# Up pairs of an MLP: w_hi meets [x_hi|x_lo] as one 512-column operand, VectorE adds the halves, GpSimd makes two weight sums

## The chip, the cores and the metric

The kernel runs on one core of a Trainium2 chip. The metric is the device time of one execution in microseconds (us); lower is better. A profiled execution also leaves a trace of every instruction and transfer, and a page that sums it up.

## What is computed

One layer of a streaming encoder: a normed and modulated hybrid mixer (short convolution branch, recurrent branch, merge gates), then a normed and modulated squared-ReLU MLP. The change lies in the MLP's first product:

```python
def sq_relu_mlp(h, w_up, w_down):
    return jnp.square(jax.nn.relu(h @ w_up)) @ w_down

h = rms_norm(x, g_pre_mlp[l]) * (1.0 + sc_f) + sh_f
y = sq_relu_mlp(h, w_mlp_up[l], w_mlp_down[l])
x = x + gt_f * rms_norm(y, g_post_mlp[l])
```

x is 512 tokens by 1024 features, w_up is 1024 by 4096 and w_down 4096 by 1024, all float32.

## The kernel before

Every float32 operand is split into a high part (`hi`, a copy rounded to the matmul's fp32r format by ScalarE) and a low part (`lo`, the rest, a subtraction by VectorE). A product is then three matmuls, made by `mm3`: l_hi by r_hi, l_hi by r_lo, l_lo by r_hi. Most of the kernel does this with 128x128 weight blocks against 512 tokens.

The MLP's up product has 32 columns of 128 features. Four of them (`NCONV`) are done in the plain way. The other 28 are done as 14 pairs (`NPAIR`), and the products of a pair follow a Strassen-like scheme: tokens are cut into two halves of 256 (`TOK`), the 1024 input features into two halves of four blocks, and the two columns of the pair are the third cut. Seven products (`PRODUCTS`) take the place of eight, each over four blocks with 256 tokens. One pair is therefore 7 x 4 x 3 = 84 matmuls of 256 columns, in the order A11, A12, S2, S1, S3, S4, A22. Here products are counted from 1 to 7 in that order. All 14 pairs run on TensorE without any other work between them (function `pair` in the last part of the listing, through `over_pairs`).

The work around the products of pair n, all in order on each engine's own queue:

- The raw weights of a pair (`up_raw`, four loads of 256 KB) come on SP's queue two pairs ahead, in two buffers; the load of pair n+2 waits until the last split of pair n.
- VectorE makes three weight sums for pair n+1: `sum_13` (1024 wide, L1453), `sum_2` (512 wide, L1458) and `sum_4` (512 wide, L1462).
- ScalarE makes the high parts: `op_hi_a1` (L1023), `op_hi_s21` (L1027, needs sum_2), `op_hi_s34` (L1031, needs sum_4), `op_hi_a22` (L1034). VectorE makes the low parts (L1520, L1525, L1530, L1535). The operands of pair n+1 take the places of pair n's as these are used up: s34 after product 6, a22 after product 7.
- ScalarE copies three 256-wide partial results out of PSUM: p1 after product 1 (`p1_copied`, which product 3 waits for, as it adds to the same bank), u2 after product 3 (which product 5 waits for), p5 after product 4 (which product 6 waits for). VectorE adds to each the bank of another product: c11 after product 2, c22 after product 5 (which product 7 waits for), c12 after product 6.
- The results are squared after a ReLU by ScalarE: `hidden_f1` (L1038, L1040) and `hidden_f2_relu`/`hidden_f2` (L1073, L1075, L1079), for pair n-1 in the course of pair n.

ScalarE's queue in a pair is: op_hi_a22, f1 ReLU, f1 square, p1 copy, op_hi_a1, u2 copy, two f2 ReLUs, p5 copy, op_hi_s21, f2 square, op_hi_s34. VectorE's is: s34 lo, a22 lo, sum_13, sum_2, c11, sum_4, a1 lo, c22, s21 lo, c12.

GpSimd takes no part in the pairs before the change. It prepares the down product: 32 sums of pieces of w_down (`pieces`, 512 KB each) are made in DRAM (`w_dn_sums`) by transfers that add. Each piece is two transfers in strict turn: a start (L732) that copies, and after it has landed an adding transfer (L734), and the next piece's start waits until that has landed:

```python
def sum_piece(n):
    dst, start, more = pieces[n]
    wait(pool, sums_in, sums_count(n))
    pool.dma_start(dst, start).then_inc(sums_in, 16)
    pool.wait_ge(sums_in, sums_count(n) + 16)
    pool.dma_start(dst, more, accum_op=ALU.add).then_inc(sums_in, 16)
```

After the pairs the down product runs in 28 groups `a`, each with two chunks of w_down (`down_hi`, `split_lo_down`) and one quad of hidden values (`hidden_hi`, `hidden_lo`), 24 matmuls of 512 columns each.

Of the kernel before, what the change touches and what calls it, by code (L numbers as in the profile page):

```python
# [5 lines left out]
def hybrid_layer_kernel(nc, x, c, w_mod, b_mod, g_pre_mix, g_post_mix, w_in, conv_a_w, conv_a_b,  # L6
# [69 lines left out]
    with ctx:  # L76
# [32 lines left out]
        def at(name, shape, off, dt=f32):  # L109
# [15 lines left out]
        h2_hi = at("h2_hi", [P, 2, NB, TOK], O_YB, f32r)  # L125
        h2_lo = at("h2_lo", [P, 2, NB, TOK], O_YB + 16 * KIB, f32r)
# [31 lines left out]
            for k, nm in enumerate("xc xc_hi xc_lo c_sb ca r_t i_t t_t a_t q_t".split())]  # L158
# [15 lines left out]
        tx_hi = [at(f"tx_hi{i}", [P, NB // 2, TOK], off, f32r)  # L174
                 for i, off in enumerate((O_HM, O_HM + 4 * KIB, O_MB, O_MB + 8 * KIB))]
        tx_lo = [at(f"tx_lo{i}", [P, NB // 2, TOK], off, f32r)
                 for i, off in enumerate((O_HM + 8 * KIB, O_HM + 12 * KIB, O_MB + 4 * KIB, O_MR))]
# [207 lines left out]
        cf2_relu = sem("cf2_relu")  # L385
# [307 lines left out]
        @block.gpsimd  # L693
        def _(pool):
            nc.gpsimd.memset(ident[:, :], 0.0).then_inc(const_ready, 1)
            pool.wait_ge(const_ready, 1)
            nc.gpsimd.affine_select(out=ident[:, :], in_=ident[:, :], compare_op=ALU.not_equal, fill=1.0,
                                    base=0, pattern=[[-1, P]], channel_multiplier=1).then_inc(const_ready, 1)
            nc.gpsimd.memset(ones[:, :], 1.0).then_inc(const_ready, 1)
            nc.gpsimd.memset(eps_t[:, :], EPS).then_inc(const_ready, 1)  # L700

            def first_units_lo(k):
                pool.wait_ge(w0_hi_ready, k + 1)
                nc.gpsimd.tensor_tensor(w0_lo[:, k % W0_RING, :], raw0[:, k, :],
                                        w0_hi[:, k % W0_RING, :].bitcast(f32), ALU.subtract).then_inc(w0_lo_ready, 1)
# [30 lines left out]
            for i in range(4):  # L736
                pool.wait_ge(unit_done, 4 * NB // 2 + 4 * i)
                nc.gpsimd.memset(modb[:, i * D:(i + 1) * D], 0.0).then_inc(zeromb_ready, 1)
            pool.wait_ge(zeromb_ready, 4)
            pool.dma_start(modb[0:1, :], b_mod[0:1, 2 * D:6 * D]).then_inc(pool_in0, 16)  # L740
            for n in range(len(pieces)):
                sum_piece(n)


        @block.scalar
        def _(act):
# [322 lines left out]
            def hidden_f2_relu(n, b):  # L1069

                act.wait_ge(prod_done, PRODUCTS * n + AFTER_P4)
                wait(act, hid_ready, NCONV + 2 * n)
                A(cf[:, 1, 0:TOK], ps[:, R1[b], 0:TOK], ACT.Relu, scale=-1.0).then_inc(cf2_relu, 1)  # L1073
                act.wait_ge(c22_ready, n + 1)
                A(cf[:, 1, TOK:SEQ], c22_sb[:, :], ACT.Relu, scale=-1.0).then_inc(cf2_relu, 1)  # L1075

            def hidden_f2(n):
                act.wait_ge(cf2_relu, 2 * n + 2)
                A(hid[:, ds(NCONV + 2 * n + 1, 1), :], cf[:, 1:2, :], ACT.Square).then_inc(hid_ready, 1)  # L1079

            def pair(n, b, more):
                first = isinstance(n, int) and n == 0
                wait(act, prod_done, PRODUCTS * n)
                if first:
                    act.wait_ge(unit_done, U_UP + NCONV)
# [4 lines left out]
                wait(act, c11_ready, n)  # L1090
# [41 lines left out]
            hidden_f2_relu(NPAIR - 1, 1)  # L1132
# [56 lines left out]
        def _(dve):  # L1189
# [347 lines left out]

            def pair(n, b, more):
                op_lo_s34(n)
                op_lo_a22(n, b)  # L1540
                if more:
                    dve.wait_ge(wop_lo_ready, SPLITS * n + 3)
                    if isinstance(n, int) and n == 0:
                        dve.wait_ge(b12_free, 1)
                    sum_13(n + 1, 1 - b)
                    sum_2(n + 1, 1 - b)
                dve.wait_ge(prod_done, PRODUCTS * n + AFTER_P2)
                dve.wait_ge(p1_copied, n + 1)
                wait(dve, cf1_relu, n)
                wait(dve, hid_ready, NCONV + 2 * n - 1)  # L1550
                V.tensor_tensor(cf[:, 0, 0:TOK], p1_sb[:, :], ps[:, R3[b], 0:TOK], ALU.add).then_inc(c11_ready, 1)
                if more:
                    sum_4(n + 1, 1 - b)
                    op_lo_a1(n + 1, 1 - b)
                dve.wait_ge(prod_done, PRODUCTS * n + AFTER_P7)
                dve.wait_ge(p5_copied, n + 1)
                wait(dve, cf2_relu, 2 * n)
                V.tensor_tensor(c22_sb[:, :], p5_sb[:, :], ps[:, R1[b], 0:TOK], ALU.add).then_inc(c22_ready, 1)
# [7 lines left out]
                V.tensor_tensor(cf[:, 0, TOK:SEQ], u2_sb[:, :], ps[:, R2[b], 0:TOK], ALU.add).then_inc(c12_ready, 1)  # L1566
# [40 lines left out]
            split_lo_down(1)  # L1607
            hidden_lo(1)
# [59 lines left out]
        def _(pe):  # L1668
# [240 lines left out]
            h11 = h2_hi[:, 0, 0:NB // 2, :], h2_lo[:, 0, 0:NB // 2, :]  # L1909
            h21 = h2_hi[:, 0, NB // 2:NB, :], h2_lo[:, 0, NB // 2:NB, :]  # L1910
            h22 = h2_hi[:, 1, NB // 2:NB, :], h2_lo[:, 1, NB // 2:NB, :]

            def pair(n, b, more):
# [3 lines left out]
                wait(pe, cf2_relu, 2 * n - 3)  # L1917
                product(OP_A11, *h11, R1[b], True, True)
# [3 lines left out]
                product(OP_A12, *h21, R3[b], True, True)  # L1922
# [11 lines left out]
                product(OP_S3, tx_hi[TX3], tx_lo[TX3], R1[b], False, True)  # L1934
                pe.wait_ge(p5_copied, n + 1)
                product(OP_S4, *h22, R2[b], False, True)
# [4 lines left out]
                product(OP_A22, tx_hi[TX4], tx_lo[TX4], R1[b], False, True)  # L1941
# [67 lines left out]
```

## Time and profile before

| | us |
|---|---|
| median of 3 runs (804.44 to 805.31) | 804.97 |
| the profiled execution | 805.0 |
| its span in the trace | 803.4 |
| TensorE matmul busy | 793.8 (99%) |
| VectorE busy | 566.2 (70%) |
| ScalarE busy | 475.8 (59%) |
| GpSimd busy | 81.5 (10%) |

The span runs from the first to the last instruction; 1.6 us of the execution lie outside it. TensorE's rows are of matmuls that overlap in the pipeline, so the distance from start to start, not the length of a row, tells what one costs. The same holds, to a smaller degree, for ScalarE and VectorE, where the next row often begins some 0.08 us before the one ahead has ended.

### The profile page before, as it was taken

Reading aid. Unit: us, or ns where it says so; the run is one execution under the profiler, and the core shown is the slowest. Engines: PE = TensorE matmul, PEld = TensorE weight load, DVE = VectorE, ACT = ScalarE, POOL = GpSimd, SP = SyncE. Lnnn points to the kernel's source line nnn. Section 1 sums busy time; section 2 is a strip of 40 time slices with the busy share of each in tenths; the row PEclk is TensorE's granted clock in tenths of the full one; section 3 lists DMA queues with packets and bytes.
Section 4 is the critical chain, followed back from the end, with each engine's and each line's share of the span. In section 5 each row is a group of like instructions: output and inputs, shape, how many; then the busy total and the mean of one; then the engine's idle time right before and its main releaser. Section 6 shows DMA issues by size and latency. Waiting matters only on the chain.

```text
span 803.4 us, 12177 instructions
## 1 busy us (share of the span) xinstructions
PE 793.8 (99%) x4196; PEld 686.3 (85%) x4196; DVE 566.2 (70%) x714; ACT 475.8 (59%) x682; POOL 81.5 (10%) x94
## 2 busy tenths in 40 slices
PE   8999999999999999999999999999999999999996
PEld 8888788888888888888888889999999988888885
DVE  4776666666676556555587479877777598887778
ACT  6457777766664434444233566666666665555654
POOL 1540000001111011111111111101110000000000
PEclk8999999999999999999999999999999999999999
DMA  9961433327589999999977866778775495665502
GB/s 321 347 178 36 111 112 111 111 85 207 141 222 320 265 244 290 261 277 265 274 195 234 211 136 153 164 203 195 176 196 139 142 364 186 199 197 181 199 1 104
DMA packets 150949, 155.73 MB, mean 194 GB/s; under 512 B 5868, under 2 KB 118660, under 8 KB 150660
## 3 DMA queue, kind: packets, MB, share of 16 engines
q1 hardware_dynamic: 139300, 121.71, 49.2%
q0 software_dynamic: 11552, 33.57, 19.6%
q8 instruction: 20, 0.33, 0.2%
q14 instruction: 13, 0.11, 0.0%
q10 hardware_dynamic: 64, 0.02, 0.0%
HBM read 153.18 MB, written 35.65 MB: 235 GB/s over the span
## 4 chain that ended last, share of the span: by engine, by line
PE 97%; DVE 1%; DMA 0%; issue 0%; ACT 0%; ACTq 0%; DVEq 0%
PE ps L446 31%; PE ps L448 31%; PE ps L447 31%; PE ps L1684 1%; DVE xs L1631 1%; PE ps L1705 0%; DMA erows<-in_b_mod_dram 0%; DVE y L1621 0%; PE ps L1849 0%; PE ps L1692 0%; PE ps L1718 0%; DVE w_lo L1570 0%; PE ps L1822 0%; PE ps L1821 0%; PE ps L1731 0%
## 5 line engine op out<-in xcount | busy, mean ns | idle before, releaser
L446 PE MATMUL ps<-ht_hi,w_hi 128*128 128x512 f32 x448 | 175.5, 392 | 0.0
L447 PE MATMUL ps<-ht_lo,w_hi 128*128 128x512 f32 x448 | 174.7, 390 | 0.0
L448 PE MATMUL ps<-ht_hi,w_lo 128*128 128x512 f32 x448 | 174.5, 390 | 0.0
L1197 DVE TENSOR_TENSOR w_lo<-raw,w_hi 128x1024 fp32r<-128x1024 f32 x68 | 82.9, 1223 | 53.0 <-ACT w_hi L756 52.2
L446 PEld LDWEIGHTS ps<-ht_hi,w_hi 128*128 128x128 f32 x448 | 84.4, 188 | 18.6 <-issue 1.0
L448 PEld LDWEIGHTS ps<-ht_hi,w_lo 128*128 128x128 f32 x448 | 84.2, 188 | 17.8
L447 PEld LDWEIGHTS ps<-ht_lo,w_hi 128*128 128x128 f32 x448 | 84.2, 188 | 17.4
L756 ACT ACTIVATE w_hi<-raw 128x1024 fp32r<-128x1024 f32 x68 | 71.1, 1051 | 36.3 <-PE ps L448 24.5
L446 PE MATMUL ps<-w_hi,hd_hi 128*128 128x512 f32 x224 | 87.3, 390 | 0.0
L448 PE MATMUL ps<-w_hi,hd_lo 128*128 128x512 f32 x224 | 87.2, 389 | 0.0
L447 PE MATMUL ps<-w_lo,hd_hi 128*128 128x512 f32 x224 | 87.2, 389 | 0.0
L446 PE MATMUL ps<-tx_hi,wop_hi 128*128 128x256 f32 x224 | 63.4, 283 | 0.0
L447 PE MATMUL ps<-tx_lo,wop_hi 128*128 128x256 f32 x224 | 63.4, 283 | 0.0
L448 PE MATMUL ps<-tx_hi,wop_lo 128*128 128x256 f32 x224 | 63.4, 283 | 0.0
L1055 ACT ACTIVATE hd_hi<-hid 128x1024 fp32r<-128x1024 f32 x28 | 29.7, 1060 | 54.1 <-PE ps L448 54.1
L1575 DVE TENSOR_TENSOR hd_lo<-hid,hd_hi 128x1024 fp32r<-128x1024 f32 x28 | 34.3, 1225 | 27.0 <-ACT hd_hi L1055 27.0
L446 PEld LDWEIGHTS ps<-w_hi,hd_hi 128*128 128x128 f32 x224 | 42.0, 188 | 9.0 <-DVE w_lo L1570 0.2
L447 PEld LDWEIGHTS ps<-w_lo,hd_hi 128*128 128x128 f32 x224 | 42.0, 188 | 8.7
L448 PEld LDWEIGHTS ps<-w_hi,hd_lo 128*128 128x128 f32 x224 | 42.0, 188 | 8.7
L734 POOL DMA_DIRECT2D w_dn_sums<-in_w_mlp_down_dram x32 | 33.3, 1040 | 155.9 <-DMA w_dn_sums<-w_dn_sums 78.1
L1387 DVE SCALAR_TENSOR_TENSOR modb<-modraw,c_act,modb 128x512 f32 (+1 forms) x64 | 47.9, 748 | 1.4 <-DMA modraw<-in_w_mod_dram 0.2
L446 PE MATMUL ps<-h_hi,wop_hi 128*128 128x256 f32 x168 | 47.5, 283 | 0.0
(255 smaller groups left out, 1716.3 us busy)
## 6 DMA issues: line engine op xcount, KB each, us to landing
raw<-in_w_in_dram SPq DMA_DIRECT2D x48, 512.0 KB, 5.4
w_dn_sums<-in_w_mlp_down_dram POOLq DMA_DIRECT2D x48, 512.0 KB, 6.4
modraw<-in_w_mod_dram SPq DMA_DIRECT2D x32, 512.0 KB, 5.7
up_raw<-in_w_mlp_up_dram SPq DMA_DIRECT2D x56, 256.0 KB, 5.0
raw_y<-w_dn_sums SPq DMA_DIRECT2D x24, 512.0 KB, 4.2
mod_raw<-in_w_mod_dram SPq DMA_DIRECT2D x32, 256.0 KB, 7.3
w_dn_sums<-w_dn_sums POOLq DMA_DIRECT2D x16, 512.0 KB, 4.9
raw<-in_w_mlp_down_dram SPq DMA_DIRECT2D x12, 512.0 KB, 4.8
```

Source lines behind the costliest of these rows:

```text
L446: nc.tensor.matmul(dst, l_hi, r_hi, start=first, stop=False, skip_group_check=chained)
L447: nc.tensor.matmul(dst, l_hi, r_lo, start=False, stop=False, skip_group_check=chained)
L448: return nc.tensor.matmul(dst, l_lo, r_hi, start=False, stop=last, skip_group_check=chained)
L734: pool.dma_start(dst, more, accum_op=ALU.add).then_inc(sums_in, 16)
L756: A(w_hi[:, slot, :], raw[:, slot, :], ACT.Copy).then_inc(w_hi_ready, 1)
L1055: A(hd_hi[:, a % 2, :, :], hid_part(upper, late, g), ACT.Copy).then_inc(hd_hi_ready, 1)
L1197: V.tensor_tensor(w_lo[:, slot, :], raw[:, slot, :], f(w_hi[:, slot, :]), ALU.subtract).then_inc(w_lo_ready, 1)
L1387: V.scalar_tensor_tensor(modb[:, ds(n * HALF, HALF)], modraw[:, j % 2, a, :], c_act[:, 2 * j + a:2 * j + a + 1], modb[:, ds(n * HALF, HALF ...
L1575: V.tensor_tensor(hd_lo[:, a % 2, :, :], hid_part(*HD_PART[p], g), f(hd_hi[:, a % 2, :, :]), ALU.subtract).then_inc(hd_lo_ready, 1)
L1631: V.scalar_tensor_tensor(xs[:, t, cs], y2[:, t % 2, cs], stat[:, t:t + 1], xs[:, t, cs], ALU.mult, ALU.add).then_inc(z_out, 1)
L1684: nc.tensor.transpose(dst, ident[:, :], ident[:, :])
```

## The change

TensorE: the two matmuls of `mm3` that share w_hi become one with 512 moving columns, of which 256 are x_hi and 256 are x_lo; they land in the two halves of the bank. The third matmul (w_lo by x_hi, 256 columns) adds to the first half. The operands x_hi and x_lo are laid out so that one access pattern covers both.

As each bank now holds two halves that must still be added, the copies p1, u2 and p5 and VectorE's c11, c22 and c12 become 512 wide, ScalarE copies the fourth result too (`c21_copy`), and VectorE adds the halves of each of the four results with a 256-wide add (`whole`, `c21_whole`). The two 256-wide f2 ReLUs become one of 512.

GpSimd: the first 21 of the 32 pieces are issued as before. Then GpSimd goes pair by pair: for n from 0 to 10 it issues piece 21+n, and in between it makes sum_2 and sum_4 of pair n+1, which VectorE no longer makes.

```diff
-            for n in range(len(pieces)):
+            EARLY_SUMS = 21
+            for n in range(EARLY_SUMS):
                 sum_piece(n)
+
+            for n in range(NPAIR):
+                b, piece = n % 2, EARLY_SUMS + n
+                if piece < len(pieces):
+                    dst, start, more = pieces[piece]
+                    pool.wait_ge(sums_in, sums_count(piece))
+                    pool.dma_start(dst, start).then_inc(sums_in, 16)
+                if n + 1 < NPAIR:
+                    raw_b = up_raw[:, 1 - b]
+                    pool.wait_ge(sums_ready, 3 * n + 4)
+                    nc.gpsimd.tensor_tensor(sums21(n + 1)[:, 0, :], sums21(n + 1)[:, 1, :], raw_b[:, 2, :],
+                                            ALU.add).then_inc(sums_ready, 1)
+                if piece < len(pieces):
+                    pool.wait_ge(sums_in, sums_count(piece) + 16)
+                    pool.dma_start(dst, more, accum_op=ALU.add).then_inc(sums_in, 16)
+                if n + 1 < NPAIR:
+                    pool.wait_ge(sums_ready, 3 * n + 5)
+                    nc.gpsimd.tensor_tensor(sums34(n + 1)[:, 1, :], sums21(n + 1)[:, 0, :], raw_b[:, 3, :],
+                                            ALU.add).then_inc(sums_ready, 1)
...
+            def c21_copy(n, b):
+                wait(act, cf2_sum, 2 * n)
+                A(c21_sb[:, :], ps[:, R1[b], :], ACT.Copy).then_inc(c21_copied, 1)
...
+                if i == RING - 1:
+                    act.wait_ge(cf1_sum, 2 * NPAIR - 1)
+                    act.wait_ge(cf2_sum, 2 * NPAIR)
                 A(w_hi[:, i % RING, :], down_raw[i % RAW_SLOTS], ACT.Copy).then_inc(w_hi_ready, 1)
...
                 wait(act, prod_done, PRODUCTS * n)
+                if not first:
+                    c21_copy(n - 1, 1 - b)
                 if first:
                     act.wait_ge(unit_done, U_UP + NCONV)
                 op_hi_a22(n, b)
...
-                A(p1_sb[:, :], ps[:, R1[b], 0:TOK], ACT.Copy).then_inc(p1_copied, 1)
+                A(p1_sb[:, :], ps[:, R1[b], :], ACT.Copy).then_inc(p1_copied, 1)
...
+            def whole(dst, parts, semaphore):
+                V.tensor_tensor(dst, parts[:, 0:TOK], parts[:, TOK:2 * TOK], ALU.add).then_inc(semaphore, 1)
...
                     sum_13(n + 1, 1 - b)
-                    sum_2(n + 1, 1 - b)
+                if not first:
+                    c21_whole(n - 1)
                 dve.wait_ge(prod_done, PRODUCTS * n + AFTER_P2)
                 dve.wait_ge(p1_copied, n + 1)
-                wait(dve, cf1_relu, n)
-                wait(dve, hid_ready, NCONV + 2 * n - 1)
-                V.tensor_tensor(cf[:, 0, 0:TOK], p1_sb[:, :], ps[:, R3[b], 0:TOK], ALU.add).then_inc(c11_ready, 1)
+                V.tensor_tensor(p1_sb[:, :], p1_sb[:, :], ps[:, R3[b], :], ALU.add).then_inc(c11_ready, 1)
                 if more:
-                    sum_4(n + 1, 1 - b)
                     op_lo_a1(n + 1, 1 - b)
...
+                whole(cf[:, 0, 0:TOK], p1_sb, cf1_sum)
...
+                whole(cf[:, 1, TOK:SEQ], p5_sb, cf2_sum)
+                dve.wait_ge(c12_ready, n + 1)
+                whole(cf[:, 0, TOK:SEQ], u2_sb, cf1_sum)
...
             split_lo_down(1)
+            c21_whole(NPAIR - 1)
             hidden_lo(1)
...
-            def product(op, x_hi, x_lo, bank, opens, closes):
+            def product(op, x, bank, opens, closes):
                 for k in range(NB // 2):
                     cs = slice(k * P, (k + 1) * P)
-                    last = mm3(ps[:, bank, 0:TOK], wop_hi[:, op, cs], wop_lo[:, op, cs], x_hi[:, k, :], x_lo[:, k, :],
-                               opens and k == 0, closes and k == NB // 2 - 1, True)
+                    nc.tensor.matmul(ps[:, bank, :].rearrange("p (a n) -> p a n", a=2), wop_hi[:, op, cs], x[:, :, k, :],
+                                     start=opens and k == 0, stop=False, skip_group_check=True)
+                    last = nc.tensor.matmul(ps[:, bank, 0:TOK], wop_lo[:, op, cs], x[:, 0, k, :],
+                                            start=False, stop=closes and k == NB // 2 - 1, skip_group_check=True)
                 last.then_inc(prod_done, 1)
```

## Rows read from the trace of the kernel before

**Rows 1.** The page's chain that ended last, by engine, share of the span.

```profile
PE 97%; DVE 1%; DMA 0%; issue 0%; ACT 0%; ACTq 0%; DVEq 0%
```

**Rows 2.** Timeline of TensorE: start, length, instruction; first and last matmul of the pairs.

```profile
503.38 0.28 PE L446 MATMUL ps<-h_hi,wop_hi 128*128 128x256 f32 x1
...
644.41 0.28 PE L448 MATMUL ps<-tx_hi,wop_lo 128*128 128x256 f32 x1
```

**Rows 3.** Timeline of TensorE in the down product: thirteen matmuls, first and last.

```profile
670.00 0.39 PE L446 MATMUL ps<-w_hi,hd_hi 128*128 128x512 f32 x1
...
672.72 0.39 PE L446 MATMUL ps<-w_hi,hd_hi 128*128 128x512 f32 x1
```

**Rows 4.** Busy time of PE, PEld, DVE, ACT, POOL in the pairs, clock, DMA.

```profile
503.34:644.46 141.12, 141.12 (x1178) 141.12 (x1176) 105.21 (x137) 97.58 (x167) 13.08 (x17) 1.00 0.70 178
```

**Rows 5.** Waits in the pairs: waiter, releaser, total us, times, longest.

```profile
POOL w_dn_sums L732 <- DMA w_dn_sums<-in_w_mlp_down_dram: 51.0, 8, 8.2
```

**Rows 6.** Timeline of ScalarE across the start of a pair.

```profile
562.73 1.06 ACT L1031 ACTIVATE wop_hi<-sums 128x1024 fp32r<-128x1024 f32 x1 [1.11 <-PE ps L448]
564.09 0.63 ACT L1034 ACTIVATE wop_hi<-up_raw 128x512 fp32r<-128x512 f32 x1 [0.30 <-PE ps L448]
564.63 0.62 ACT L1038 ACTIVATE cf<-cf 128x512 f32<-128x512 f32 x1
565.41 0.63 ACT L1040 ACTIVATE hid<-cf 128x512 f32 x1 [0.16 <-ACT cf L1038]
565.95 0.37 ACT L1093 ACTIVATE p_sb<-ps 128x256 f32<-128x256 f32 x1
```

**Rows 7.** ScalarE reading 512 columns of PSUM: least, median, greatest ns.

```profile
L1012 ACT ACTIVATE relu_t<-ps x4: 572/575/597, 494.9 to 504.1; 128x512 f32<-128x512 f32 x4
```

**Rows 8.** Timeline of VectorE in a pair.

```profile
571.29 0.42 DVE L1558 TENSOR_TENSOR c_sb<-p_sb,ps 128x256 f32<-128x256 f32 x1 [1.71 <-PE ps L448]
571.63 1.22 DVE L1525 TENSOR_TENSOR wop_lo<-sums,wop_hi 128x1024 fp32r<-128x1024 f32 x1
...
575.04 0.69 DVE L1535 TENSOR_TENSOR wop_lo<-up_raw,wop_hi 128x512 fp32r<-128x512 f32 x1
```

**Rows 9.** Timeline of GpSimd: starts (L732) and adding transfers (L734) of w_down pieces.

```profile
465.59 1.04 POOL L734 DMA_DIRECT2D w_dn_sums<-in_w_mlp_down_dram  x1 [4.05 <-DMA w_dn_sums<-in_w_mlp_down_dram]
472.05 0.68 POOL L732 DMA_DIRECT2D w_dn_sums<-in_w_mlp_down_dram  x1 [5.42 <-DMA w_dn_sums<-in_w_mlp_down_dram]
476.40 1.03 POOL L734 DMA_DIRECT2D w_dn_sums<-in_w_mlp_down_dram  x1 [3.68 <-DMA w_dn_sums<-in_w_mlp_down_dram]
...
502.93 1.03 POOL L734 DMA_DIRECT2D w_dn_sums<-in_w_mlp_down_dram  x1 [3.68 <-DMA w_dn_sums<-in_w_mlp_down_dram]
...
527.25 1.04 POOL L734 DMA_DIRECT2D w_dn_sums<-in_w_mlp_down_dram  x1 [5.39 <-DMA w_dn_sums<-w_dn_sums]
536.50 0.52 POOL L732 DMA_DIRECT2D w_dn_sums<-w_dn_sums  x1 [8.20 <-DMA w_dn_sums<-in_w_mlp_down_dram]
...
603.27 1.03 POOL L734 DMA_DIRECT2D w_dn_sums<-in_w_mlp_down_dram  x1 [5.36 <-DMA w_dn_sums<-w_dn_sums]
```

**Rows 10.** Timeline of SP's queue: loads of raw weights.

```profile
525.50 2.36 SPq L655 DMA_DIRECT2D up_raw<-in_w_mlp_up_dram  x4
```

**Rows 11.** Timeline of VectorE in the first pair: the 1024-wide sum of pair 1.

```profile
506.49 1.22 DVE L1453 TENSOR_TENSOR sums<-up_raw 128x1024 f32<-128x1024 f32 x1
```

**Rows 12.** GpSimd's two-input operations of 512 elements in the whole span: count, busy, mean ns.

```profile
L709 POOL TENSOR_TENSOR ht_lo<-xnt,ht_hi 128x512 fp32r<-128x512 f32 x7 | 9.1, 1297 | 11.5 <-ACT ht_hi L788 11.3
```

**Rows 13.** Timeline of VectorE early in the kernel, an operation of 8 elements.

```profile
51.48 1.77 DVE L1223 SCALAR_TENSOR_TENSOR sp<-sp 128x8 f32<-128x8 f32 x1
53.29 0.17 DVE L1225 TENSOR_SCALAR sp<-cols 128x8 f32<-128x8 f32 x1
```

**Rows 14.** Timeline of GpSimd at the same time.

```profile
51.38 1.85 POOL L704 TENSOR_TENSOR w_lo<-raw,w_hi 128x768 fp32r<-128x768 f32 x1
```

**Rows 15.** Timeline of VectorE behind the last pair: splits of chunks 2 and 3.

```profile
648.20 2.35 DVE L1570 TENSOR_TENSOR w_lo<-raw,w_hi 128x1024 fp32r<-128x1024 f32 x2
```

More of the change, by code:

```diff
@@ L173, in hybrid_layer_kernel @@
         tx = at("tx", [P, 4, NB // 2 * TOK], O_HT + 16 * KIB)
[L174 to L177, printed above, removed]
+        tx01 = at("tx01", [P, 2, 2, NB // 2, TOK], O_HM, f32r)
+        tx2 = at("tx2", [P, 2, NB // 2, TOK], O_MB, f32r)
+        tx3 = at("tx3", [P, 3, NB // 2, TOK], O_MB + 8 * KIB, f32r)
+        tx_both = [tx01[:, :, 0], tx01[:, :, 1], tx2[:, :], tx3[:, 0::2]]
+        tx_hi = [part[:, 0] for part in tx_both]
+        tx_lo = [part[:, 1] for part in tx_both]
         wop_hi = at("wop_hi", [P, PRODUCTS, QUAD], O_RING, f32r)
@@ L384, in hybrid_layer_kernel @@
         cf1_relu = sem("cf1_relu")
-        cf2_relu = sem("cf2_relu")
+        cf1_sum = sem("cf1_sum")
+        cf2_sum = sem("cf2_sum")
+        c21_copied = sem("c21_copied")
         hid_ready = sem("hid_ready")
@@ L1067, in down_copy, with hidden_f2_relu @@
                 A(dst[:, tb, :], ps[:, D_BANK[p] + tb, :], ACT.Copy).then_inc(d_copied, 1)
[L1069 to L1075, printed above, removed]
+            def hidden_f2_relu(n):
+                act.wait_ge(cf2_sum, 2 * n + 2)
+                A(cf[:, 1, :], cf[:, 1, :], ACT.Relu, scale=-1.0).then_inc(cf1_relu, 1)
             def hidden_f2(n):
-                act.wait_ge(cf2_relu, 2 * n + 2)
+                act.wait_ge(cf1_relu, 2 * n + 2)
                 A(hid[:, ds(NCONV + 2 * n + 1, 1), :], cf[:, 1:2, :], ACT.Square).then_inc(hid_ready, 1)
@@ L1131, in _ @@
             down_hi(2)
-            hidden_f2_relu(NPAIR - 1, 1)
+            act.wait_ge(prod_done, PRODUCTS * NPAIR)
+            c21_copy(NPAIR - 1, 1)
+            hidden_f2_relu(NPAIR - 1)
             down_hi(3)
@@ L1536, in op_lo_a22, with c21_whole @@
                                 ALU.subtract).then_inc(wop_lo_ready, 1)
+            def whole(dst, parts, semaphore):
+                V.tensor_tensor(dst, parts[:, 0:TOK], parts[:, TOK:2 * TOK], ALU.add).then_inc(semaphore, 1)
+            def c21_whole(n):
+                dve.wait_ge(c21_copied, n + 1)
+                wait(dve, hid_ready, NCONV + 2 * n if not isinstance(n, int) or n else 0)
+                whole(cf[:, 1, 0:TOK], c21_sb, cf2_sum)
             def pair(n, b, more):
+                first = isinstance(n, int) and n == 0
                 op_lo_s34(n)
@@ L1542, in pair @@
                     dve.wait_ge(wop_lo_ready, SPLITS * n + 3)
-                    if isinstance(n, int) and n == 0:
+                    if first:
                         dve.wait_ge(b12_free, 1)
                     sum_13(n + 1, 1 - b)
-                    sum_2(n + 1, 1 - b)
+                if not first:
+                    c21_whole(n - 1)
                 dve.wait_ge(prod_done, PRODUCTS * n + AFTER_P2)
                 dve.wait_ge(p1_copied, n + 1)
-                wait(dve, cf1_relu, n)
-                wait(dve, hid_ready, NCONV + 2 * n - 1)
-                V.tensor_tensor(cf[:, 0, 0:TOK], p1_sb[:, :], ps[:, R3[b], 0:TOK], ALU.add).then_inc(c11_ready, 1)
+                V.tensor_tensor(p1_sb[:, :], p1_sb[:, :], ps[:, R3[b], :], ALU.add).then_inc(c11_ready, 1)
                 if more:
-                    sum_4(n + 1, 1 - b)
                     op_lo_a1(n + 1, 1 - b)
+                dve.wait_ge(c11_ready, n + 1)
+                if not first:
+                    dve.wait_ge(hid_ready, NCONV + 2 * n - 1)
+                whole(cf[:, 0, 0:TOK], p1_sb, cf1_sum)
                 dve.wait_ge(prod_done, PRODUCTS * n + AFTER_P7)
                 dve.wait_ge(p5_copied, n + 1)
-                wait(dve, cf2_relu, 2 * n)
-                V.tensor_tensor(c22_sb[:, :], p5_sb[:, :], ps[:, R1[b], 0:TOK], ALU.add).then_inc(c22_ready, 1)
+                V.tensor_tensor(p5_sb[:, :], p5_sb[:, :], ps[:, R1[b], :], ALU.add).then_inc(c22_ready, 1)
                 if more:
@@ L1565, in pair @@
                 dve.wait_ge(u2_copied, n + 1)
-                V.tensor_tensor(cf[:, 0, TOK:SEQ], u2_sb[:, :], ps[:, R2[b], 0:TOK], ALU.add).then_inc(c12_ready, 1)
+                V.tensor_tensor(u2_sb[:, :], u2_sb[:, :], ps[:, R2[b], :], ALU.add).then_inc(c12_ready, 1)
+                dve.wait_ge(c22_ready, n + 1)
+                if not first:
+                    dve.wait_ge(hid_ready, NCONV + 2 * n)
+                whole(cf[:, 1, TOK:SEQ], p5_sb, cf2_sum)
+                dve.wait_ge(c12_ready, n + 1)
+                whole(cf[:, 0, TOK:SEQ], u2_sb, cf1_sum)
             def split_lo_down(i):
@@ L1916, in pair @@
                 pe.wait_ge(wop_lo_ready, SPLITS * n + 1)
-                wait(pe, cf2_relu, 2 * n - 3)
-                product(OP_A11, *h11, R1[b], True, True)
+                wait(pe, c21_copied, n - 1)
+                product(OP_A11, h11, R1[b], True, True)
                 if isinstance(n, int) and n == 1:
@@ L1921, in pair @@
                 wait(pe, c11_ready, n - 1)
-                product(OP_A12, *h21, R3[b], True, True)
+                product(OP_A12, h21, R3[b], True, True)
                 pe.wait_ge(wop_lo_ready, SPLITS * n + 2)
@@ L1933, in pair @@
                     pe.wait_ge(tx_lo_ready, 3)
-                product(OP_S3, tx_hi[TX3], tx_lo[TX3], R1[b], False, True)
+                product(OP_S3, tx_both[TX3], R1[b], False, True)
                 pe.wait_ge(p5_copied, n + 1)
-                product(OP_S4, *h22, R2[b], False, True)
+                product(OP_S4, h22, R2[b], False, True)
                 pe.wait_ge(wop_lo_ready, SPLITS * n + 4)
@@ L1940, in pair @@
                     pe.wait_ge(tx_lo_ready, 4)
-                product(OP_A22, tx_hi[TX4], tx_lo[TX4], R1[b], False, True)
+                product(OP_A22, tx_both[TX4], R1[b], False, True)
             over_pairs(pe, pair)
```

42 lines of the change are left out of this document (21 added, 21 removed).

## The prediction

> **What bounds the kernel now.** I read the page's chain first: TensorE is 97% of it [rows 1], so a microsecond saved or lost on TensorE's path is one in the time. Then TensorE's timeline in the pairs. The first matmul starts at 503.38, the last at 644.41 plus a step [rows 2]: 141.15 us for 14 x 84 = 1176 matmuls, 120.0 ns each and 10.08 us a pair, with no gap. In the down product twelve steps of 512 columns take 2.72 us, 226.7 ns each [rows 3]. Twice the columns cost 106.7 ns more, so a matmul carries about 13.3 ns that do not depend on its columns. The busy times of the stage tell the slack around it: per pair VectorE 7.52 of 10.08 us and ScalarE 6.97 [rows 4], and TensorE waits for neither. The waits of the stage show the one long thing in it: GpSimd sits 51.0 us in 8 waits for an adding transfer to land [rows 5]. Today nobody waits for GpSimd there. That row is the key to this change.
>
> **The change on TensorE.** Per weight block 3 x 120.0 = 360.0 ns become 226.7 + 120.0 = 346.7. Over 14 x 7 x 4 = 392 blocks that is -5.2 us; a product becomes 1.387 us and a pair 9.71. A moving operand in two runs of 256 is not in the trace; I price it at nothing, as each matmul reads runs of at least 256 columns today, and the bound above is that the joined matmul saves nothing, 240 ns for it, which is the old 10.08.
>
> **ScalarE, in front of product 3.** Product 3 waits for the p1 copy. Today ScalarE starts a22 about 0.2 us after a pair ends and gets to p1 at 565.95 to 566.32 [rows 6], 2.46 us into the pair, where product 3 starts at 2.88. Now c21_copy stands in front, and p1 is 512 wide. A 512-wide read of PSUM is 0.575 us [rows 7]. The chain is 0.2 + c21 0.55 + a22 0.54 + ReLU 0.78 + square 0.54 (start-to-start distances of rows 6) + p1 0.575 = 3.2 us, and two products are now 2.77. So TensorE stalls 0.4 us in each pair, and a pair is 10.15 us, no shorter than before. The u2 and p5 copies (+0.2 us each) stay in front of products 5 and 6 by about 0.5 us, and one ReLU of 512 for two of 256 is no loss.
>
> **VectorE.** Away go sum_2 and sum_4, each of a22 lo's size (0.69 long, less 0.08 of overlap, 0.61). Three PSUM adds grow from 0.34 to about 0.61 and four 256-wide adds of halves come, 0.34 each by the nearest start-to-start distance [rows 8]: -1.22 + 0.81 + 1.36 = +0.95, so 8.5 us a pair. By itself that fits.
>
> **GpSimd's sums hold VectorE up.** A two-input operation of 512 elements takes GpSimd 1.30 us [rows 12]. While one of 768 ran from 51.38 to 53.23 [rows 14], VectorE's two-input operation of 8 elements, begun at 51.48, took 1.77 us until 53.25, where the next small one took 0.17 [rows 13]. The two exclude one another. So two sums a pair hold VectorE for up to 2.6 us: 8.5 + 2.6 = 11.1 us a pair, already more than 10.08. Bounds: 8.5 if they fall into VectorE's idle time, 11.1 if never; as VectorE would be busy nearly without a break, I take 11.1 for a pair whose sums come undelayed.
>
> The Trainium skill ("SBUF — State Buffer", the section on the shared port) says the same as a rule: VectorE with two SBUF inputs and a GpSimd operation that reads SBUF lock one port pair for a whole instruction. The trace agrees, with the 1.77 us row.
>
> **GpSimd's queue ties the sums to the transfers.** This is the largest term. In GpSimd's in-order loop sum_4 of pair n+1 stands behind the adding transfer of piece 21+n, that behind the landing of its start, and that behind the landing of the piece before's adding transfer. Call A(n) the time at which the adding transfer of piece 21+n is issued. From A(n-1) to A(n) the loop needs one landing of each kind; sum_2 lies in the flight of the start, and sum_4 in that of the adding transfer. What does a round cost? From 502.93 to 603.27 there are eight rounds, 12.54 us each; the least round of all is 465.59 to 476.40, 10.81 us [rows 9]. All are longer than a pair. Before the change this cost nothing, since nothing in the pairs waited for it and the sums in DRAM are only wanted in the down product. Now the pairs wait for it.
>
> I take 12.1 us a round. The adding transfer issued at 527.25 held its successor back for 9.25 us [rows 9]; raw loads had been issued from 525.50 to 527.86 [rows 10]. In the new order they follow a22 lo, some 5.4 us after A(n-1) (2.4 to sum_4's end, 3.0 for s34, c21, a22 and its low part), miss most of the adding transfer and share the engines with the start.
>
> When does it begin? sum_13 of pair 1 ends at 507.71 [rows 11]; sum_2 on GpSimd ends at 509.05. The start of piece 21 landed long before (GpSimd issues it at 472.05 [rows 9] and then stands still for 35 us). So A(0) = 509.05, sum_4 of pair 1 is done at 511.4, just in time for s34 after product 6 of pair 0. A(10) = 509.05 + 10 x 12.1 = 630.05, for the last of the eleven pieces.
>
> What waits for sum_4 of pair n+1: op_hi_s34, the last of ScalarE's operations in pair n. Behind it on ScalarE's queue stand c21_copy, a22, the f1 ReLU and square and the p1 copy of pair n+1, and for p1 product 3 of pair n+1. (The s34 operand itself is wanted by product 5 only; its queue is what bites first.) From sum_4's end to product 3: s34 1.06 + 0.55 + 0.54 + 0.78 + 0.54 + 0.575, about 4.0 us. So the pairs go at the transfers' pace, 12.1 us, with TensorE standing 2.4 us in front of product 3 of each. VectorE (11.1) has room in that; a22 lo, late too, only delays raw loads that are wanted a pair later.
>
> The sum, against the profiled execution (805.0, which is the median's 804.97):
> - A(10) 630.05, adding transfer issued 1.04, sum_4 of pair 11 1.30 and 0.1 of latency: 632.5
> - ScalarE's chain to product 3 of pair 11: 4.0; products 3 to 7: 6.93: 643.4
> - pair 12, with VectorE held: 11.1; pair 13, without sums: 10.15: 664.65
> - the pairs ended at 644.53 before: +20.1.
>
> **Behind the pairs.** Chunk 3's low part was done at 650.55 [rows 15]; its first use is six matmuls into group 1 (about 644.6 + 30 x 0.227 = 651.4). VectorE now has c12 +0.27 and three adds of 0.34 in front: 651.85, a stall of 0.4 us, once. ScalarE's chunk 3 waits for the same adds. The down product is otherwise the same, and its sums are ready at about 637, before the first is loaded.
>
> Total: 805.0 + 20.1 + 0.4 = 825.5.
>
> **Rivals.**
> - *The transfers keep pace and VectorE with the held port sets it.* 13 pairs at 11.1: +13.3, less 0.3 in the last, 818. For it: nothing but that fewer raw loads per microsecond compete; against it: no round was ever under 10.81. The Trainium skill ("DMA: Bandwidth & Descriptors", anatomy of a GpSimd transfer) gives 2.0 us plus the bytes over 436 GB/s, an estimated 3.2 us for 512 KB and so some 6.4 us for the two in turn. If that held here, this rival or the next would be true; the rounds of rows 9 say twice that. 0.10
> - *Neither binds, only the p1 copy does.* 14 x (10.15 - 10.08) + 0.4 = +1.4: 806.4. It needs rounds below 10 us and sums in VectorE's idle time. 0.03
> - *Faster: TensorE's saving arrives whole.* -5.2 + 0.4: 800.2. Its place is ScalarE's chain in front of product 3; it decides if that chain is at most 2.77 us instead of 3.2 and GpSimd's round under 9.7. For it: there are idle gaps of 1.1 and 0.3 us on ScalarE around the pair's start; against it: both lie in front of waits for products, not for ScalarE. 0.06
> - *TensorE's clock falls in the stalls.* The granted clock is 1.00 throughout the pairs, with no gap [rows 4]; 2.4 us of standing in each 12.1 is new. At half the clock a pair's 9.71 us grow by half of the time spent so, which costs nothing until they exceed 12.1, that is until 4.8 us of a pair are at 1.2 GHz. If 7 us of each of ten were: +1.1 each, 837. 0.06
> - *The rounds are as long as the worst stretch, 13.5 us.* A(10) = 644: 839.5. 0.05
> - The forecast, rounds of 11 to 13.2 us: 814.5 to 836.5. 0.70
>
> The range 812 to 838 takes in the forecast's own and the first rival. A change of 0.2% (1.6 us) is about what a measurement of this kernel can tell from none. Faster: 0.06. Within 0.2%: the p1 rival, 0.03. Slower: 0.91.
>
> **What would show it.** GpSimd's timeline: waits of 4 to 8 us in front of both transfers with the sums between them, A to A about 12 us from 509 to 630. TensorE: starts of w_hi matmuls 227 ns and of w_lo 120 ns apart; gaps of about 2.4 us in front of every third product from pair 2 to 11, released by ScalarE's p1 copy, itself behind s34 that waits for GpSimd; gaps of 0.4 us in pair 13. VectorE: two-input rows of 1.5 to 2.5 us beside GpSimd's sums. The pairs should take 161 us, the rest of the kernel what it did. Wrong it would be if rounds are shorter than any seen (then look at the transfers' landing times with the pieces 22 to 24 gone from 480 to 503), or if the last sums land so late that the chain of pairs 1 to 3 differs.

## The result and the profile after

The changed kernel takes 831.5 us (median of 4 runs, 826.5 to 835.4) against 805.1 before: a ratio of 1.0325, 95% interval 1.0261 to 1.0388. The forecast was 825.5, range 812 to 838. Its profiled execution took 829.06 us with a span of 827.4, 24.0 over the profiled span before; the sums below are made against that one, so they account for 3.5 of the 6.0 us by which the median lies above the forecast.

The page's chain that ended last, by engine, answers to [rows 1]:

```profile
PE 78%; DMA 12%; DVE 3%; ACT 3%; issue 2%; POOL 0%; SPq 0%; DVEq 0%; ACTq 0%
```

Transfers, 0% of the chain before, are 12% of it, and the page's next line names `w_dn_sums`, the sums of w_down that nobody waited for.

Timeline of GpSimd in the pairs (L754 start of a piece, L758 sum_2, L762 adding transfer, L765 sum_4); it answers to [rows 9]:

```profile
507.91 1.28 POOL L758 TENSOR_TENSOR sums<-sums,up_raw 128x512 f32<-128x512 f32 x1 [33.48 <-DVE sums L1485]
509.15 1.04 POOL L762 DMA_DIRECT2D w_dn_sums<-in_w_mlp_down_dram  x1
509.76 1.76 POOL L765 TENSOR_TENSOR sums<-sums,up_raw 128x512 f32<-128x512 f32 x1
517.20 0.69 POOL L754 DMA_DIRECT2D w_dn_sums<-in_w_mlp_down_dram  x1 [5.68 <-DMA w_dn_sums<-in_w_mlp_down_dram]
517.80 1.43 POOL L758 TENSOR_TENSOR sums<-sums,up_raw 128x512 f32<-128x512 f32 x1
524.16 1.07 POOL L762 DMA_DIRECT2D w_dn_sums<-in_w_mlp_down_dram  x1 [4.94 <-DMA w_dn_sums<-in_w_mlp_down_dram]
524.76 1.80 POOL L765 TENSOR_TENSOR sums<-sums,up_raw 128x512 f32<-128x512 f32 x1
...
632.94 1.05 POOL L762 DMA_DIRECT2D w_dn_sums<-in_w_mlp_down_dram  x1 [1.84 <-DMA w_dn_sums<-w_dn_sums]
633.57 1.74 POOL L765 TENSOR_TENSOR sums<-sums,up_raw 128x512 f32<-128x512 f32 x1
```

GpSimd stands 33.48 us in front of the first sum, then each round has one wait in front of a start and one in front of an adding transfer. From 509.15 to 632.94 are ten rounds, 12.38 us each.

How one late sum reaches TensorE shows in ScalarE's timeline across the start of pair 2, counted from 0 (to be read beside [rows 6]):

```profile
526.66 1.06 ACT L1055 ACTIVATE wop_hi<-sums 128x1024 fp32r<-128x1024 f32 x1 [4.41 <-POOL sums L765]
527.62 0.58 ACT L1062 ACTIVATE c_sb<-ps 128x512 f32<-128x512 f32 x1
528.10 0.62 ACT L1058 ACTIVATE wop_hi<-up_raw 128x512 fp32r<-128x512 f32 x1
528.62 0.62 ACT L1066 ACTIVATE cf<-cf 128x512 f32<-128x512 f32 x1
529.38 0.63 ACT L1068 ACTIVATE hid<-cf 128x512 f32 x1
529.92 0.58 ACT L1123 ACTIVATE p_sb<-ps 128x512 f32<-128x512 f32 x1
```

and in TensorE's at the same place:

```profile
526.57 0.39 PE L1954 MATMUL ps<-h,wop_hi 128*128 128x512 f32 x1
526.80 0.28 PE L1956 MATMUL ps<-h,wop_lo 128*128 128x256 f32 x1
530.55 0.60 PE L1954 MATMUL ps<-tx,wop_hi 128*128 128x512 f32 x1 [3.47 <-ACT p_sb L1123]
530.95 0.42 PE L1956 MATMUL ps<-tx,wop_lo 128*128 128x256 f32 x1
531.17 0.63 PE L1954 MATMUL ps<-tx,wop_hi 128*128 128x512 f32 x1
```

sum_4 ends at 526.56, ScalarE has stood 4.41 us for it and starts s34 at 526.66; the four operations that stand behind s34 on its queue push the p1 copy to 530.50, and product 3 of pair 2 starts there. From the matmuls before the gap one also reads the new steps: 526.57 to 526.80, 0.23 us for the joined one, 0.12 for the other. The last rows show 0.62 for a block (530.55 to 531.17) that takes 0.346 otherwise. The granted clock of the stretches from 526 to 530 and 530 to 534 tells why:

```profile
526.00:530.00 4.00, 1.08 (x7) 0.68 (x5) 2.25 (x3) 3.20 (x6) 0.56 (x1) 1.00 0.84 126
530.00:534.00 4.00, 3.45 (x11) 2.96 (x12) 4.00 (x4) 2.12 (x5) 2.01 (x2) 0.60 0.76 206
```

After 3.47 us without a matmul the clock was granted at 0.60 on average, which is mostly its lower level of 1.2 GHz. That happened in three of the fourteen pairs.

The waits in the pairs, longest in total first, answer to [rows 5]:

```profile
POOL sums L758 <- DVE sums L1485: 47.7, 7, 33.5
POOL w_dn_sums L754 <- DMA w_dn_sums<-in_w_mlp_down_dram: 43.1, 10, 5.7
POOL w_dn_sums L762 <- DMA w_dn_sums<-w_dn_sums: 25.5, 8, 4.3
ACT wop_hi L1055 <- POOL sums L765: 25.3, 10, 4.4
PEld ps L1954 <- ACT p_sb L1123: 20.3, 10, 3.8
PE ps L1954 <- ACT p_sb L1123: 17.2, 11, 3.5
```

That is the chain link by link: landings, GpSimd, ScalarE's s34 ten times, TensorE eleven times through the p1 copy. The pairs as a whole, beside [rows 4]:

```profile
503.49:667.20 163.71, 145.97 (x786) 123.37 (x784) 141.37 (x164) 109.96 (x167) 53.70 (x47) 0.97 0.66 165
```

They end at 667.2 instead of 644.5, +22.7; the rest behind them takes 160.2 instead of 158.9, +1.3. Together they are the 24.0.

### The profile page after: what moved, and what is told of

Its sections match the earlier page's. It is cut to its first block, busy times and chain, and to the rows that moved or that the text cites. A ratio compares the mean times of both kernels' runs of the same rounds, so it can differ in the third digit from the quotient of the medians.

```text
span 827.4 us, 11450 instructions
## 1 busy us (share of the span) xinstructions
PE 798.5 (97%) x3804; PEld 668.5 (81%) x3804; DVE 604.1 (73%) x744; ACT 489.3 (59%) x682; POOL 118.2 (14%) x120
## 4 chain that ended last, share of the span: by engine, by line
PE 78%; DMA 12%; DVE 3%; ACT 3%; issue 2%; POOL 0%; SPq 0%; DVEq 0%; ACTq 0%
PE ps L450 24%; PE ps L452 24%; PE ps L451 24%; DMA w_dn_sums<-in_w_mlp_down_dram 8%; DMA w_dn_sums<-w_dn_sums 4%; PE ps L1954 2%; PE ps L1956 1%; DMA mod_raw<-in_w_mod_dram 1%; DVE xs L1680 1%; PE ps L1754 1%; DVE y L1670 0%; PE ps L1898 0%; ACT p_sb L1123 0%; DVE w_lo L1618 0%; ACT tx L1042 0%
## 5 line engine op out<-in xcount | busy, mean ns | idle before, releaser
L1954 PE MATMUL ps<-tx,wop_hi 128*128 128x512 f32 x224 | 85.6, 419 | 17.7 <-ACT p_sb L1123 17.2
L1954 PEld LDWEIGHTS ps<-tx,wop_hi 128*128 128x128 f32 x224 | 44.3, 198 | 32.6 <-ACT p_sb L1123 20.3
L1956 PE MATMUL ps<-tx,wop_lo 128*128 128x256 f32 x224 | 64.9, 290 | 0.0
L1954 PE MATMUL ps<-h,wop_hi 128*128 128x512 f32 x168 | 60.3, 397 | 0.0
L1956 PE MATMUL ps<-h,wop_lo 128*128 128x256 f32 x168 | 47.1, 280 | 0.0
```

What stands on the lines that cost most here:

```text
L1954: nc.tensor.matmul(ps[:, bank, :].rearrange("p (a n) -> p a n", a=2), wop_hi[:, op, cs], x[:, :, k, :], start=opens and k == 0, stop=False ...
L1956: last = nc.tensor.matmul(ps[:, bank, 0:TOK], wop_lo[:, op, cs], x[:, 0, k, :], start=False, stop=closes and k == NB // 2 - 1, skip_group_ ...
```

## The experiments

Each is timed against the kernel before on the same chip; the ratio's 95% interval is in brackets. The experiments ran on four chips (e1 to e4, e5 to e8, e9 and e10, e11), where the kernel before took 805.3, 805.3, 805.6 and 805.4 us, so small differences between them are read from the ratios. "Pair" is the distance of the starts of two pairs on TensorE's timeline.

### e1_vector_sums: GpSimd's part taken back

```diff
-            for n in range(EARLY_SUMS):
+            for n in range(len(pieces)):
                 sum_piece(n)
-            for n in range(NPAIR):
-                b, piece = n % 2, EARLY_SUMS + n
...
...
                     sum_13(n + 1, 1 - b)
+                    sum_2(n + 1, 1 - b)
...
                 if more:
+                    sum_4(n + 1, 1 - b)
                     op_lo_a1(n + 1, 1 - b)
```

> The changed kernel with sum_2 and sum_4 back on VectorE and GpSimd's 32 pieces as before; TensorE's joined matmuls, the wide copies and the adds of halves stay. My theory (GpSimd's sums tied to the transfers cost nearly all): the pairs come down from about 161 us to 14 x 10.15 = 142, the kernel to 806 (804 to 808). Rival (the wide copies and halves adds are too much for VectorE): VectorE has 8.5 + 1.2 = 9.7 us of work in a pair, and if that becomes the pace with its waits the pairs take 11 us, 154 in all, 818.

Measured: 809.1 us, 1.0049 (1.0032 to 1.0066). Of the 26 us, 22 are gone with GpSimd's part. The stall in front of product 3 is there in every pair. ScalarE's timeline and TensorE's, where it ends:

```profile
576.60 0.60 ACT L1042 ACTIVATE c_sb<-ps 128x512 f32<-128x512 f32 x1 [0.28 <-PE ps L1938]
577.10 0.62 ACT L1038 ACTIVATE wop_hi<-up_raw 128x512 fp32r<-128x512 f32 x1
577.62 0.62 ACT L1046 ACTIVATE cf<-cf 128x512 f32<-128x512 f32 x1
578.37 0.63 ACT L1048 ACTIVATE hid<-cf 128x512 f32 x1
578.91 0.58 ACT L1103 ACTIVATE p_sb<-ps 128x512 f32<-128x512 f32 x1
```

```profile
579.11 0.28 PE L1938 MATMUL ps<-h,wop_lo 128*128 128x256 f32 x1
579.54 0.50 PE L1936 MATMUL ps<-tx,wop_hi 128*128 128x512 f32 x1 [0.16 <-ACT p_sb L1103]
579.88 0.28 PE L1938 MATMUL ps<-tx,wop_lo 128*128 128x256 f32 x1
```

The p1 copy ends at 579.49 and product 3 starts at 579.54, 0.31 us later than the step of 0.12 would have it; other pairs show 0.3 to 0.46. The first block behind the stall costs another 0.1, and in most pairs a product takes 1.415 instead of 1.387. Pair: 10.35 (forecast 10.15), and the median lies 1 us above the 804 to 808 that were expected. The rival's 11 us did not come.

### e2_sums_alone: GpSimd's part alone

The kernel before with the loop over pairs on GpSimd and without VectorE's sum_2 and sum_4, nothing else.

> The kernel before with nothing but GpSimd's part of the change: 21 pieces ahead, then piece and sums in turn, pair by pair. My theory: ten rounds of 12.4 us from 509 set the pace, though TensorE, ScalarE's copies and VectorE's adds are the old ones: 822 to 832. Rival (the joined matmul and its halves cost most): 805 to 810.

Measured: 836.2 us, 1.0391 (1.0372 to 1.0410). GpSimd's part alone costs at least as much as the whole change, and more than the 822 to 832 expected; the two intervals overlap a little. Its adding transfers are issued from 509.56 to 640.91, ten rounds of 13.14 us, 7.6 us more in all than in the changed kernel. The pace is that of the rounds with the old matmuls too; why they are longer here, no run tells. Pair 12, the last in which GpSimd makes sums and with no piece tied to it, took 10.08 us, as before the change: at that pace the held port cost nothing.

### e3_untied and e4_narrow: the sums kept on GpSimd, the landings out of their way

```diff
-            EARLY_SUMS = 21
+            EARLY_SUMS = 24
...
+            def transfer(t):
+                dst, start, more = pieces[t // 2]
+                pool.wait_ge(sums_in, 16 * t)
+                if t % 2 == 0:
+                    pool.dma_start(dst, start).then_inc(sums_in, 16)
+                else:
+                    pool.dma_start(dst, more, accum_op=ALU.add).then_inc(sums_in, 16)
...
                     pool.wait_ge(sums_ready, 3 * n + 5)
                     nc.gpsimd.tensor_tensor(sums34(n + 1)[:, 1, :], sums21(n + 1)[:, 0, :], raw_b[:, 3, :],
                                             ALU.add).then_inc(sums_ready, 1)
+                transfer(2 * EARLY_SUMS + n)
```

The transfers inside the loop over pairs are taken out in turn. e4_narrow has 0:8 for the last index of each operand of the two sums; it leaves out the other 504 columns, so its output is not the layer's, and only its time is of use.

> The changed kernel, GpSimd's sums kept, but untied: 24 pieces ahead, then in each pair sum_2, sum_4 and after them one transfer whose predecessor was issued a pair ago, so that no sum stands behind a landing. The three transfers left over follow. My theory: what is left is the p1 copy and the port that VectorE and GpSimd exclude each other from, 10.15 to 11.1 us a pair, 806 to 819, likelier 814. Rival (the wait on landings is not the cost, the rest is): 826 or more.

> As the run before it, but GpSimd's two sums are 8 columns wide instead of 512 (the other 504 columns of the sums are left out, a constant stands there), so that they hold VectorE for next to nothing. If the excluded port costs what is left: 806, the p1 copy alone. If the p1 copy and VectorE's own work set it: the same as the run before it.

Measured: 810.4 us, 1.0072 (1.0055 to 1.0089), and with the narrow sums 809.2, 1.0053 (1.0035 to 1.0070). With the same sums on the same engine, 21 us go when no sum stands behind a landing. Three more pieces also go ahead of the pairs here, and a pair has one transfer instead of two; but e1_vector_sums has all the transfers in the pairs that the kernel before has, and they cost it nothing like this. What the excluded port costs in time is the difference of the two, 1.2 us, within the spread of the two intervals. VectorE's busy time in the pairs, third in each row behind PE and PEld, of e3_untied:

```profile
503.66:647.92 144.26, 141.53 (x786) 119.59 (x784) 136.39 (x164) 111.28 (x167) 58.12 (x42) 1.00 0.63 159
```

and of e4_narrow:

```profile
503.15:647.05 143.90, 141.20 (x786) 119.57 (x784) 115.89 (x164) 111.43 (x167) 20.74 (x45) 1.00 0.63 164
```

The same 164 instructions are 20.5 us longer beside full-width sums: VectorE is held, 1.6 us a pair, but the pairs last as long (144.3 and 143.9). The held time lies in what was VectorE's waiting. Its waits in front of c22, for product 5, are in e3_untied

```profile
DVE p_sb L1602 <- PE ps L1958: 7.0, 12, 3.4
```

and in e4_narrow

```profile
DVE p_sb L1606 <- PE ps L1962: 26.1, 14, 3.4
```

which is 19.1 of the 20.5 us.

### e5_p1_first and e6_p1_first_untied: the chain in front of the p1 copy

```diff
                 op_hi_a22(n, b)
-                if not first:
-                    hidden_f1(n - 1)
...
                 A(p1_sb[:, :], ps[:, R1[b], :], ACT.Copy).then_inc(p1_copied, 1)
+                if not first:
+                    hidden_f1(n - 1)
```

> e1_vector_sums (sums on VectorE) with one more edit: on ScalarE the f1 ReLU and square of the pair before go behind the p1 copy instead of in front. My theory (the chain in front of the p1 copy is what stalls TensorE before product 3, 0.37 us and 0.1 of restart in each pair of 10.35): the stall goes, a pair is 9.8 to 9.9 us, 809.1 - 14 x 0.5 = 802. Rival (VectorE, 9.2 us busy in a pair, has become the pace): 806 to 809, with waits for VectorE before product 7 in place of the stall.

> e3_untied (GpSimd's sums, no wait on a landing in front of them) with the same edit. If VectorE held by GpSimd is cover only because of the stall before product 3, its price shows here: 14 pairs up to 11.1 us, 815. If most of the held time falls into VectorE's idle time as in e3_untied: 803, about 1 us over the kernel with the sums on VectorE.

Measured: 804.5 us, 0.9988 (0.9977 to 0.9998), with the sums on VectorE; 804.7, 0.9993 (0.9985 to 1.0002), with them on GpSimd. Both lie between their two forecasts (802 and 806 to 809; 803 and 815). In e5_p1_first a pair is 9.89 where a product takes 1.415, 9.71 where it takes 1.387; both occur in one execution, the first up to 583.6, the second from 593.9 on, with a stall of 0.4 us for c22 between them. So the stall was the p1 chain, TensorE's saving then arrives for a good part, and it is small. What comes behind the pairs takes 1.2 us more than before in both.

In e6_p1_first_untied the pairs take 9.88 to 9.93 whichever of the two a product takes. Where it takes 1.387, product 7 starts about 0.1 us late, right behind c22. VectorE's c22 and TensorE's matmuls there:

```profile
571.49 0.68 DVE L1602 TENSOR_TENSOR p_sb<-p_sb,ps 128x512 f32<-128x512 f32 x1
```

```profile
572.08 0.28 PE L1958 MATMUL ps<-h,wop_lo 128*128 128x256 f32 x1
572.31 0.47 PE L1956 MATMUL ps<-tx,wop_hi 128*128 128x512 f32 x1
```

VectorE has no idle time left in twelve pairs of this kernel:

```profile
514.38:633.17 118.79, 118.79 (x674) 102.49 (x673) 118.79 (x145) 95.70 (x144) 51.74 (x36) 1.00 0.62 159
```

That is 9.90 us a pair. With its own sums (e5_p1_first) it is busy 67.82 of the 69.26 us of seven pairs, 9.69 a pair. So here the held port begins to bind, at 9.9 us a pair and not at 11.1, and the sums on GpSimd take 0.2 us a pair more of VectorE's time than the sums on VectorE. The time of the whole kernel does not show it (804.5 and 804.7).

### e7_sum4_ahead and e8_more_rounds: the position of a sum, the number of rounds

The first edit below is e7's, the second e8's:

```diff
-                if piece < len(pieces):
-                    pool.wait_ge(sums_in, sums_count(piece) + 16)
-                    pool.dma_start(dst, more, accum_op=ALU.add).then_inc(sums_in, 16)
                 if n + 1 < NPAIR:
                     pool.wait_ge(sums_ready, 3 * n + 5)
...
+                if piece < len(pieces):
+                    pool.wait_ge(sums_in, sums_count(piece) + 16)
+                    pool.dma_start(dst, more, accum_op=ALU.add).then_inc(sums_in, 16)
```

```diff
-            EARLY_SUMS = 21
+            EARLY_SUMS = 18
```

> The changed kernel with sum_4 ahead of the wait for the piece's start and of its adding transfer; the turn of piece and sums is otherwise kept. My theory (the rate of the rounds sets the pace, not what stands directly in front of a sum): rounds still last some 12.4 us, only each sum comes about 5.5 us earlier in its round, once: 831.5 - 5.5 = 826 (822 to 829). Rival (it is the one wait directly in front of sum_4): 808 to 812.

> The changed kernel with 18 pieces ahead instead of 21, so that 14 instead of 11 are tied to the pairs. The last sum (of pair 13) then lies 12 rounds behind the first instead of 10, and two pairs of 10.3 us become rounds of 12.4: 831.5 + 4.2 = 836 (832 to 840). Rival (something that happens once at the stage's start or end costs it): 831.5.

Measured: e7 821.6 us, 1.0206 (1.0191 to 1.0220); e8 835.6, 1.0368 (1.0352 to 1.0383). e8 has three more tied pieces and a median 4.1 us above the changed kernel's (forecast +4.2). That fits the forecast but is no proof of it: the changed kernel's own interval, 1.0261 to 1.0388, takes it in, and e8's rounds were longer too, 13.06 us each in the ten to 639.67 of its profiled execution and 12.74 in all twelve. e7 is 10 us under the changed kernel where 5.5 were expected, just outside the 822 to 829 given: besides the position its rounds were shorter, 511.48 to 629.31, 11.78 us each against 12.38. The rival (808 to 812: only the wait directly in front of sum_4) is excluded; every round, 11.0 us at least, is still longer than a pair, so the sums still fall behind.

### e9_tail, e10_tail_untied and e11_chunk1: behind the last pair

e9 is made on e5 and e10 on e6, both with this edit:

```diff
             hidden_lo(1)
-            hidden_sum(D_A11, 0)
             split_lo_down(2)
             split_lo_down(3)
+            hidden_sum(D_A11, 0)
```

e11 is made on e9, with this one:

```diff
                     hidden_lo(0)
+                    split_lo_down(1)
                 dve.wait_ge(prod_done, PRODUCTS * n + AFTER_P3)
...
             over_pairs(dve, pair)
-            split_lo_down(1)
```

> e5_p1_first with one more edit: VectorE splits chunks 2 and 3 of the down product ahead of the first hidden sum, so that the four adds put in front behind the last pair no longer make chunk 3 late. My theory: the 1.2 us by which the rest of the kernel is longer than in the kernel before goes: 804.5 - 1.2 = 803.3, 0.2 to 0.3% under the kernel before. Rival (the stage behind the pairs waits for something else): 804.5.

> e6_p1_first_untied with the same edit, GpSimd making the two sums: 803.5, as the kernel with the sums on VectorE; if VectorE's freed time counted for anything it would be under that one.

> e9_tail with one more edit: in the last pair VectorE makes the low part of the down product's chunk 1 ahead of c12 and the adds of halves. In e9_tail and e5_p1_first TensorE waits 0.7 us for exactly that part, six matmuls into the down product, where the edit of e9_tail (chunk 3) changed nothing. My theory now: the 1.2 us go, 804.3 - 1.2 = 803.1. Rival (the wait moves to the next operand in line): 804.3.

Measured: e9 804.3 us, 0.9987 (0.9978 to 0.9996), no change against e5, as its rival said; e10 805.0, 1.0000 (0.9988 to 1.0011). The edit moved the wrong chunk. In e9_tail TensorE's wait is still there,

```profile
643.38 0.50 PE L450 MATMUL ps<-w_hi,hd_hi 128*128 128x512 f32 x1 [0.73 <-DVE w_lo L1600]
```

and VectorE's timeline says for which part, the one of chunk 1, behind c12 and two adds of halves:

```profile
640.83 0.68 DVE L1590 TENSOR_TENSOR u_sb<-u_sb,ps 128x512 f32<-128x512 f32 x1
641.43 0.42 DVE L1551 TENSOR_TENSOR cf<-p_sb 128x256 f32<-128x256 f32 x1
641.77 0.42 DVE L1551 TENSOR_TENSOR cf<-u_sb 128x256 f32<-128x256 f32 x1
642.10 1.22 DVE L1600 TENSOR_TENSOR w_lo<-raw,w_hi 128x1024 fp32r<-128x1024 f32 x1
```

e11, which moves that one, has no such wait in its trace and takes 803.6 us, 0.9980 (0.9970 to 0.9990). Its interval overlaps e9's, so the gain is read from the traces: behind the last pair's last matmul the kernel takes 159.1 us in e11, 160.2 in e9_tail and 158.9 before. It is the only version here that beats the kernel before by 0.2%: the joined matmuls, both small sums on VectorE, and three changes of order.

## Why the prediction was right, and where it was not

**TensorE's saving.** Right as to the step: 0.346 us a block in the undisturbed stretches. It missed that a product often takes 1.415 us instead of 1.387, in stretches of many pairs, without any wait in the trace; that takes half of the saving (9.89 against 9.71 us a pair, 10.08 before).

**The p1 copy.** Right in place and sign, small in size: 10.35 us a pair in e1_vector_sums for 10.15. The step's 0.4 of stall measured 0.3 to 0.46; what was left out is 0.1 of restart and the slower products. e5_p1_first proves the place, 4.6 us for one reordering.

**The held port, 11.1 us a pair.** The step that failed in size. The exclusion itself is real (20.5 us of VectorE's time, e3_untied against e4_narrow; in the changed kernel the a1 low part has a median of 1.77 us where it had 1.22 before). But "I take 11.1 for a pair whose sums come undelayed" was too much: pair 12 of the changed kernel took 10.26, pair 12 of e2_sums_alone 10.08, and the 14 pairs of e3_untied last 0.4 us longer in all than those of e4_narrow. Even with no idle time left to VectorE, in e6_p1_first_untied, a pair takes 9.9. The waits of the kernel before showed where held time could go, into VectorE's idle time in front of c22:

```profile
DVE c_sb L1558 <- PE ps L448: 23.7, 14, 3.9
```

The miss cost the forecast only 0.8 us, because the sum used the term for pair 12 alone. The rule of the Trainium skill ("SBUF — State Buffer", the section on the shared port) agrees with the trace as to which operations exclude one another; what it costs is read from the waits.

**The rounds.** Right, and nearly all of the effect. Shown from four sides: without the tie 810.4, without GpSimd's part 809.1, that part alone 836.2, sums earlier in the round 821.6. A(0) was 509.15 (forecast 509.05). A round took 12.38 us for 12.1, so A(10) was 632.94 for 630.05. The pairs ended 2.6 us later than forecast: +2.9 for these rounds, +0.3 for ScalarE's chain (4.33 us from sum_4's end at 635.31 to product 3 at 639.64), +0.2 for products 3 to 7 of pair 11 and -0.8 for pair 12. That the pace came within 0.3 us of the 12.1 is partly luck: the forecast itself allowed 11 to 13.2, and the four tied kernels differ by 1.4 us a round. The estimate by the Trainium skill's formula for GpSimd's transfers ("DMA: Bandwidth & Descriptors", anatomy of one DMA), 6.4 us for the two, would have had the tie cost nothing; measured rounds are 11.8 to 13.1 in the four tied kernels, so the measurement decides.

**Behind the pairs.** Sign right, place wrong, size 1.3 us for 0.4. Not chunk 3 but chunk 1 was late, with a wait of 0.74 us; e11_chunk1 takes 1.0 of the 1.3 away. The rest lies ahead of the down product's first matmul, which starts 0.60 us after the pairs' last one (667.10 to 667.70) where it was 0.24 before; that is so in e11_chunk1 too, and no run tells why. I had looked at the last split of the row and not asked which operand is wanted first.

**The clock.** It did fall, in three pairs of the profiled execution, after stalls of 3.47, 1.85 and 2.52 us (one of 2.36 left it alone); products 3 and 4 then took 4.5 us together instead of 2.9. That TensorE has room for this between two late sums is argued, not shown: s34 waited for GpSimd ten times and for TensorE three times, and no run separates the two. The runs of the changed kernel spread over 8.9 us, those of the kernel before over 1.1; whether that is the transfers or the clock stays open too.

## What to carry to other kernels

Before work is put on an engine that looks 10% busy, read what its queue waits for: an in-order queue that waits on round trips of 12 us cannot serve a loop of 10 us, however little it computes. Issue a transfer of such a chain only where the one ahead has surely landed, behind the work that others wait for. And price every copy that is added in front of the one that frees the accumulator: here 0.7 us of ScalarE's time in the wrong order undid the whole saving of the wider matmul, and moving two operations behind it gave 4.6 us back. Nor did the engine that the sums were to relieve gain by it: once nothing else stalled, VectorE was busy 9.9 us a pair beside GpSimd's sums and 9.7 with its own.

## What the runs showed of the hardware

Two matmuls of 512 and 256 columns in turn run at 0.346 us a block or at 0.354, for tens of microseconds at a time, at a granted clock of 1.00 both times; in e5_p1_first the change came at a stall (592.47), and other traces show it at stalls in either direction, but in e6_p1_first_untied also at a product's start without one (562.49). What decides between the two stays open. Behind a stall the first block takes about 0.1 us more. A GpSimd sum of 512 elements takes 1.3 us alone and up to 2.20 (e2_sums_alone) beside VectorE's two-input work, and a VectorE low part of 1024 elements took up to 3.18 us instead of 1.22. One begun at 572.60 ended at 575.74, around a sum_4 from 572.90 to 574.65, so each of the two was longer than alone, though the low part's row starts first.
